# One weight split instead of four, a rope multiply moved from GpSimd to VectorE, and an earlier place for the modulation loads

## The chip, the cores and the metric

The kernel runs on one core of a Trainium2 chip. The metric is device time in microseconds (us) of one execution. The engines are TensorE (PE: matmuls into the PSUM memory), VectorE (DVE), ScalarE (ACT), GpSimd (POOL) and SyncE (SP, which here only issues transfers). Each engine works through its own queue of instructions in order; semaphores tie the queues together.

## What is computed

Two models in a row on one sequence of 512 tokens with 1024 channels, in float32. The first has four blocks, the second two, the first of these with attention and the other with a long convolution, each followed by an MLP. Cut to what matters here:

```python
def mixer_a(h, w_in, v_gain, w_s, b_s, w_out):        # blocks A0 and A3
    proj = h @ w_in                                   # 1024 -> 3 x 2048
    u, v, z = proj[..., :2048], rms_norm(proj[..., 2048:4096], v_gain), proj[..., 4096:]
    mixed = einsum('gij,bcjgd->bcigd', tril(w_s), v) + b_s
    return (u * mixed * silu(z)) @ w_out

def mixer_b(h, w_in, q_gain, k_gain, w_out):          # block B: 3 patterns x 8 heads of 128
    q = apply_partial_rotary(rms_norm(qkv[:, :, 0, g], q_gain[g]), cos, sin)
    k = apply_partial_rotary(rms_norm(qkv[:, :, 1, g], k_gain[g]), cos, sin)
    ...                                               # dilated window attention, merged by its log sums

def apply_partial_rotary(x, cos, sin):                # of the first 32 of 128 channels
    rot = concatenate([x1 * cos - x2 * sin, x2 * cos + x1 * sin])

mod_l = silu(c) @ w_mod[i] + b_mod[i]                 # second model: 6 x 1024 numbers per block
mod_c = silu(c_ctx) @ w_mod[i] + b_mod[i]
```

Block C is a mixer of causal means. The second model then has a differential attention D, an MLP M0, a hyena mixer H and an MLP M1. The vectors mod_l and mod_c are computed while A0 and A3 run, since nothing before the second model needs them.

## The kernel before

The blocks follow one another on the chip; by the profile's time they are A0 0 to 434 us, B 434 to 1144, C 1144 to 1470, A3 1470 to 1885, D 1885 to 2340, M0 2340 to 2716, H 2716 to 3010 and M1 3010 to 3387.

**Weights.** All weights come in 236 panels of 128 partitions x 2048 columns (1 MB each). SP loads panel p into one of three slots of `Wr` once PE has used panel p−3 (line 306). Matmuls work on a reduced format, so each weight and activation is written as a sum of a high and a low part, and a product is three matmuls (lines 504 to 506: high x high, low x high, high x low). ACT rounds `Wr` to the high part `Wh` (line 1178, 128x2048 at once); POOL forms the low part `Wl = Wr - Wh` (line 319, in four pieces of 512 columns, and only the last one signals `LO`). PE waits for `LO` at the start of a panel (`begin`). ACT and POOL do the split of panel p+2 at a fixed place in their work on panel p (`ahead`).

**Order.** Nothing is scheduled by a program: each engine's function writes its queue by hand, and numbered events on counting semaphores (`did`, `of`, `now`) give the waits. A moved line of the source is a moved instruction.

**Value stage of mixer A** (loop over n = 0 to 7, two tiles u per panel). PE makes a tile of v; ACT squares it and sums (line 1298, `ssA`); DVE copies it to `vA` (line 1846), after the second tile adds the sums (line 1850, 128x4), and then works on the modulation: `mod_use` multiplies a half panel of `w_mod` (`modw`, two buffers) by the two silu vectors and accumulates into `macc` and `szA` (lines 1831 and 1834, 128x512). In A0 there are two accumulators up to the fourth group of columns, in A3 one. After every second panel PE sums them over the partitions (line 640, `mod_sum`). ACT issues the loads of `modw` (line 1281), each waiting until DVE has used its buffer (`modr`); it does so one half panel ahead, between the squares.

**Query and key stage of mixer B** (four iterations i, in each three patterns g, query and key, two heads f: 12 tiles t in 6 panels). PE makes a tile and, for the one before, the sum of squares over the channels (line 695); ACT takes the root into `rs` (line 1353, two buffers), copies and squares; DVE's `rest` takes the reciprocal (line 1918), scales the tile into `QB` or `KB` (line 1923), and begins the rope on the first 32 partitions: a shuffle into a spare buffer (line 1930: `tmp` or `acc` in turn) and its product with the sine (line 1932). POOL multiplies the tile itself by the cosine (line 375) and adds the spare (line 378). On POOL the split of a panel stands behind the rope of the tile before.

Mixer D has a rope of its own on DVE, the helper `rope` (lines 1792 to 1800), with both products there.

Of the kernel before, what the change touches and what calls it, by code (L numbers as in the profile page):

```python
# [308 lines left out]
def pool_program(E, pool):  # L309
# [3 lines left out]
    def split(p):  # L313

        s = p % SLOTS
        pool.wait_ge(*HI.of(p))
        for c in range(0, 2048, 512):
            part = slice(c, c + 512)
            last = pool.tensor_tensor(E.Wl[:, s, part], E.Wr[:, s, part], E.Wh[:, s, part].bitcast(F32), ALU.subtract)  # L319
        last.then_inc(*LO.did(p))  # L320

    def ahead(*name):
        p = E.at[name] + 2
# [46 lines left out]
    def rope(i, t):  # L370
        g, qk, f = t // 4, t // 2 % 2, t % 2
        q = (E.KB if qk else E.QB)[0:32, g, f, :]
        spare = E.acc[0:32, :] if t % 2 else tmp[0:32, 3, :]
        pool.wait_ge(*V.of("B", "swap", i, t))
        pool.tensor_tensor(q, q, E.ropeB[:, 0, :], ALU.mult).then_inc(*G.did("B", "cos", i, t))
        pool.wait_ge(*G.of("B", "cos", i, t))
        pool.wait_ge(*V.of("B", "rp", i, t))
        pool.tensor_tensor(q, q, spare, ALU.add).then_inc(*G.did("B", "rope", i, t))

# [789 lines left out]
def act_program(E, act):  # L1169
# [96 lines left out]
    def mixer_a(L, j, before, y_before):  # L1266
        ssA = E.ssA
        if before:
            gate(before)
        else:  # L1270
            act.wait_ge(*X.of("PK"))
        act.dma_start(E.wsr, I["a_w_s"][j].rearrange("g i j -> i g j")).then_inc(*E.signals["ld_a"].did(L, "ws"))
        act.dma_start(E.bA[:].rearrange("p g n -> p (g n)"),
                      I["a_b_s"][j].rearrange("g i -> (g i)").partition_broadcast(P)).then_inc(*E.signals["ld_a"].did(L, "bs"))
        norm(L, E.Ah, before, summed=None if before else L)

        def mod_load(nb, kp):
            src = I["w_mod_2"][j].rearrange("(k p) n -> p k n", p=P)[:, 2 * kp:2 * kp + 2, nb * 512:nb * 512 + 512]
            if nb or kp >= 2:
                act.wait_ge(*V.of("modr", L, *((nb, kp - 2) if kp >= 2 else (nb - 1, kp + 2))))  # L1280
            act.dma_start(E.modw[:, kp % 2, :, :], src).then_inc(*MODW[kp % 2].did(L, nb, kp))

        for n in range(8):
            q = n % 2
            if n < 2:
                mod_load(0, 2 * n)
            if n == 0:
                mod_load(0, 1)
            for u in range(2):
                b = v_bank(n, u)  # L1290
                act.wait_ge(*T.of(L, "v", n, u))
                if n >= 2:
                    act.wait_ge(*V.of("ss", L, n - 2))
                for jj in range(2):
                    t = 2 * u + jj
                    if n + u:
                        act.wait_ge(*A.of(L, "vq", n if u else n - 1, (2 * u + jj - 2) % 4))
                    act.activation(sq[:, jj, 0:256], ps[b][:, jj * 256:(jj + 1) * 256] if n else ps[b + jj][:, 0:256], ACT.Square,
                                   accum_out=ssA[:, 4 + 4 * q + t:5 + 4 * q + t]).then_inc(*A.did(L, "vq", n, t))
                if n and u == 0:  # L1300
                    mod_load(n // 2, 2 * q + 1)
                elif 0 < n < 7:
                    mod_load((n + 1) // 2, 2 * (1 - q))
            ahead(L, "v", n)
        act.wait_ge(*V.of("ss", L, 7))
        act.activation(ssA[:, 12:16], ssA[:, 0:4], ACT.Sqrt, bias=eps[:, 0:1], scale=1.0 / AW).then_inc(*A.did(L, "vrms"))
        for half in range(2):
            for q in range(4 * half, 4 * half + 4):
                mod_load(q + 4, 0)
                mod_load(q + 4, 1)  # L1310
                for f in range(2):
                    act.wait_ge(*T.of(L, "z", q, f))
                    if q:
                        act.wait_ge(*V.of(L, "szr", q - 1, f))
                    elif f == 0:
                        act.wait_ge(*X.of("modsum", L, 3, 0 if j else 1))
                    act.activation(E.szA[:, f, :], ps[2 + f][:], ACT.Silu).then_inc(*A.did(L, "z", q, f))
                ahead(L, "z", q)
                if q == 7 and L == "A3":
                    load_context()  # L1320
                mod_load(q + 4, 2)
                mod_load(q + 4, 3)
                for f in range(2):
                    act.wait_ge(*V.of(L, "yu", q, f))
                    if q % 4 + f == 0:
                        if half or y_before:
                            act.wait_ge(*T.of(*((L, "o", 0, 7) if half else y_before)))
                    act.activation(Yh[:, (q % 4) * 2 + f, :], tmp[:, f, :], ACT.Copy).then_inc(*A.did(L, "yh", q, f))
                ahead(L, "u", q)
            if half and L == "A3":  # L1330
                act.wait_ge(*X.of("modsum", L, 11, 0))
                act.dma_start(E.ropeD[:], I["k_ropeD"]).then_inc(*E.signals["ld_r"].did(0))
                act.dma_start(E.PD[:, 0, 0:256], I["attn_lambda_2"][0].rearrange("a n -> (a n)").partition_broadcast(P)).then_inc(*E.signals["ld_r"].did(1))
            out(L, half, half == 1, x, before)
# [369 lines left out]
def dve_program(E, dve):  # L1704
# [12 lines left out]
    def pinned():  # L1717

        dve.sem_inc(E.pins, 1)
# [182 lines left out]
    def mixer_b():  # L1902
# [11 lines left out]
        def rest(i, t):  # L1914
            g, qk, f, r = t // 4, t // 2 % 2, t % 2, t % 2
            dst = (KB if qk else QB)[:, g, f, :]
            dve.wait_ge(*A.of("B", "sqrt", i, t))
            dve.reciprocal(rs[:, r, :], rs[:, r, :]).then_inc(*V.did())  # L1918
            dve.wait_ge(*V.now())
            dve.wait_ge(*A.of("B", "cp", i, t))  # L1920
            if i and t == 0:
                dve.wait_ge(*X.of("B", "end", i - 1))
            dve.scalar_tensor_tensor(dst, tmp[:, t % 3, :], pk(E, "b_k_gain" if qk else "b_q_gain", g), rs[:, r, :],
                                     ALU.mult, ALU.mult).then_inc(*V.did("B", "qk", i, t))
            dve.wait_ge(*V.of("B", "qk", i, t))
            if t >= 2:
                dve.wait_ge(*G.of("B", "rope", i, t - 2))
            swapped = (acc if r else tmp[:, 3, :])[0:32, :]
            pinned()
            dve.stream_shuffle(swapped, dst[0:32, :], SWAP).then_inc(*V.did("B", "swap", i, t))  # L1930
            dve.wait_ge(*V.of("B", "swap", i, t))
            dve.tensor_tensor(swapped, swapped, ropeB[:, 1, :], ALU.mult).then_inc(*V.did("B", "rp", i, t))

        def scores(i, u):
            hh, j = B_UNITS[u]
# [481 lines left out]
```

## Time and profile before

| | us |
|---|---|
| median of 3 runs (3387.80 to 3389.63) | 3388.09 |
| the profiled execution | 3388.09 |
| its span, from the first to the last instruction | 3386.3 |
| PE busy in it | 3201.2 (95%) |
| DVE busy | 1671.2 (49%) |
| POOL busy | 1564.2 (46%) |
| ACT busy | 1081.4 (32%) |

The mean granted clock of TensorE is 0.976 of full speed. A group in the rows below has the form: line, engine, operation, output and inputs by name, shapes, count, then busy time in us, mean ns of one, and the idle time of the engine before them with the work whose end released it. In a timeline the first number is the start from the beginning of the span and the second the duration (from the start of the first to the end of the last where "x4" joins several); brackets hold the idle time before it. The end of a matmul is modelled.

### The profile page before, as it was taken

To read this page: it belongs to the slowest core of one execution; us is meant where nothing else is said; L and a number is where in the kernel's file an instruction comes from. 1 tells how busy PE (TensorE), PEld (TensorE's weight loads), DVE (VectorE), ACT (ScalarE), POOL (GpSimd) and SP (SyncE) were. 2 spreads that over 40 slices of the span, in tenths; PEclk is the share of its full clock that TensorE was granted. 3 is DMA by queue.
4 is the path that set the end of the run, shared out by engine and by line. 5 is a ranking of instruction groups with operands and counts; after the bars stand their busy time and mean duration, and the time that the engine had idled before them with its cause. 6 is when DMAs were issued, how large, how long until landed. Compare 5 with 4: busy or idle time off the path is not lost.

```text
span 3386.3 us, 39299 instructions
## 1 busy us (share of the span) xinstructions
PE 3201.2 (95%) x16146; PEld 2636.2 (78%) x16146; DVE 1671.2 (49%) x2169; ACT 1081.4 (32%) x1423; POOL 1564.2 (46%) x1138
## 2 busy tenths in 40 slices
PE   6999999999999999999999799999999998889998
PEld 5988878787878788789887677766888676668886
DVE  5753474747373443535546466665222375741223
ACT  3221243333342332332212444444222332142221
POOL 3544475646473454444443411136554564445443
PEclk9999999999999999999999899999999999889998
DMA  4544421112121233345444111102233242023331
GB/s 143 172 162 139 146 98 64 63 63 66 60 75 51 87 100 89 98 135 177 149 150 134 59 42 38 50 30 95 90 98 100 75 160 89 14 69 93 100 100 62
DMA packets 278708, 320.03 MB, mean 95 GB/s; under 512 B 6771, under 2 KB 244994, under 8 KB 278339
## 3 DMA queue, kind: packets, MB, share of 16 engines
q1 hardware_dynamic: 239808, 245.38, 22.7%
q10 hardware_dynamic: 38722, 72.15, 6.3%
q8 instruction: 128, 2.10, 0.3%
q14 instruction: 50, 0.40, 0.0%
HBM read 311.22 MB, written 6.29 MB: 94 GB/s over the span
## 4 chain that ended last, share of the span: by engine, by line
PE 85%; DVE 8%; ACT 3%; issue 2%; POOL 1%; DMA 0%; ACTq 0%; SPq 0%; DVEq 0%; POOLq 0%
PE ps L504 24%; PE ps L505 24%; PE ps L506 24%; PE psx L935 2%; PE psx L712 1%; PE psx L695 1%; PE ps L739 1%; PE ps L967 1%; PE psx L504 1%; PE psx L505 1%; PE psx L506 1%; PE psx L673 1%; DVE PB L1941 1%; POOL Wl L319 1%; PE psx L640 1%
## 5 line engine op out<-in xcount | busy, mean ns | idle before, releaser
L319 POOL TENSOR_TENSOR Wl<-Wr,Wh 128x512 fp32r<-128x512 f32 x928 | 1276.3, 1406 | 1567.7 <-ACT Wh L1178 1567.7
L504 PE MATMUL ps<-Ah,Wh 128*128 128x512 f32 x2016 | 811.9, 403 | 31.8 <-DVE Al L1739 15.1
L506 PE MATMUL ps<-Ah,Wl 128*128 128x512 f32 x2016 | 789.2, 391 | 0.0
L505 PE MATMUL ps<-Al,Wh 128*128 128x512 f32 x2016 | 789.1, 391 | 0.0
L1178 ACT ACTIVATE Wh<-Wr 128x2048 fp32r<-128x2048 f32 x232 | 442.9, 1909 | 366.8 <-DMA Wr<-in_w_mlp_in_dram 110.2
L504 PEld LDWEIGHTS ps<-Ah,Wh 128*128 128x128 f32 x2016 | 381.1, 189 | 126.4 <-issue 39.2
L505 PEld LDWEIGHTS ps<-Al,Wh 128*128 128x128 f32 x2016 | 381.3, 189 | 86.2 <-issue 9.6
L506 PEld LDWEIGHTS ps<-Ah,Wl 128*128 128x128 f32 x2016 | 380.7, 189 | 80.8
L504 PE MATMUL ps<-Yh,Wh 128*128 128x512 f32 x1088 | 425.5, 391 | 1.7 <-DVE Yl L1790 1.7
L506 PE MATMUL ps<-Yh,Wl 128*128 128x512 f32 x1088 | 423.8, 389 | 0.0
L505 PE MATMUL ps<-Yl,Wh 128*128 128x512 f32 x1088 | 423.7, 389 | 0.0
L504 PE MATMUL ps<-Wh,Ah 128*128 128x256 f32 x960 | 278.3, 290 | 14.2 <-DVE Al L1739 11.8
L505 PE MATMUL ps<-Wl,Ah 128*128 128x256 f32 x960 | 273.8, 285 | 0.0
L506 PE MATMUL ps<-Wh,Al 128*128 128x256 f32 x960 | 273.7, 285 | 0.0
L504 PEld LDWEIGHTS ps<-Yh,Wh 128*128 128x128 f32 x1088 | 204.6, 188 | 44.5 <-DVE Yl L1790 2.2
L506 PEld LDWEIGHTS ps<-Yh,Wl 128*128 128x128 f32 x1088 | 204.4, 188 | 42.6
L505 PEld LDWEIGHTS ps<-Yl,Wh 128*128 128x128 f32 x1088 | 204.6, 188 | 42.0
L1834 DVE SCALAR_TENSOR_TENSOR macc<-modw,sc,macc 128x512 f32<-128x512 f32 x168 | 168.9, 1005 | 118.6 <-DMA modw<-in_w_mod_dram 112.1
L504 PEld LDWEIGHTS ps<-Wh,Ah 128*128 128x128 f32 x960 | 186.5, 194 | 16.9 <-issue 16.9
L505 PEld LDWEIGHTS ps<-Wl,Ah 128*128 128x128 f32 x960 | 186.6, 194 | 1.9 <-issue 1.9
L506 PEld LDWEIGHTS ps<-Wh,Al 128*128 128x128 f32 x960 | 186.4, 194 | 0.0
L1918 DVE RECIPROCAL rs<-rs 128x512 f32<-128x512 f32 x48 | 160.6, 3346 | 47.2 <-ACT rs L1353 47.1
(352 smaller groups left out, 3895.0 us busy)
## 6 DMA issues: line engine op xcount, KB each, us to landing
Wr<-in_a_w_in_dram SPq DMA_DIRECT2D x48, 1024.0 KB, 6.6
modw<-in_w_mod_dram ACTq DMA_DIRECT2D x96, 512.0 KB, 5.4
Wr<-in_b_w_in_dram SPq DMA_DIRECT2D x40, 1024.0 KB, 5.1
Wr<-in_w_mlp_in_dram SPq DMA_DIRECT2D x32, 1024.0 KB, 5.7
Wr<-in_w_mlp_out_dram SPq DMA_DIRECT2D x32, 1024.0 KB, 5.2
Wr<-in_a_w_out_dram SPq DMA_DIRECT2D x16, 1024.0 KB, 5.3
Wr<-in_c_w_in_dram SPq DMA_DIRECT2D x16, 1024.0 KB, 5.7
Wr<-in_attn_w_qkv_dram SPq DMA_DIRECT2D x12, 1024.0 KB, 5.1
```

The source lines that it names most:

```text
L319: last = pool.tensor_tensor(E.Wl[:, s, part], E.Wr[:, s, part], E.Wh[:, s, part].bitcast(F32), ALU.subtract)
L504: pe.matmul(o, ah, bh, start=first, stop=False)
L505: pe.matmul(o, ah, bl, start=False, stop=False)
L506: return pe.matmul(o, al, bh, start=False, stop=last)
L640: m = pe.matmul(psx[:, 1, c:c + 1], t[:, r * P:(r + 1) * P], ones[:, 0:1], start=True, stop=True)
L673: m = pe.matmul(psx[:, 2 * f, t * P:(t + 1) * P], E.vst[:, f, t * P:(t + 1) * P], E.wsT[:, q, :], start=True, stop=True)
L695: pe.matmul(psx[:, 2 + r, :], ones[:], sq[:, r, :], start=True, stop=True).then_inc(*X.did("B", "ssq", i, t))
L712: m = pe.matmul(psf[:, pos * P:(pos + c) * P], QB[:, g, hh, j * P:(j + 1) * P], KB[:, g, hh, t * P:(t + c) * P], start=True, stop=True)
L935: m = pe.matmul(psf[:, c:c + k1 - k0], q[64 * r:64 * r + 64, h, j * P:(j + 1) * P], k[64 * r:64 * r + 64, h, k0:k1], start=True, stop=True)
L1178: act.activation(E.Wh[:, s, :], E.Wr[:, s, :], ACT.Copy).then_inc(*HI.did(p))
L1834: dve.scalar_tensor_tensor(t, w, E.sc2[:, k, who:who + 1], t, ALU.mult, ALU.add).then_inc(*V.did("mac", L, nb, who, k))
L1918: dve.reciprocal(rs[:, r, :], rs[:, r, :]).then_inc(*V.did())
```

## The change

It has three parts.

1. POOL splits a panel by one subtraction of 128x2048 instead of four of 128x512: 928 instructions become 232. `LO` is signalled by it, as before by the last of the four.
2. In mixer B the product with the cosine is DVE's. `rest` calls the helper `rope`, which shuffles, multiplies the spare by the sine, multiplies the tile in place by the cosine, and signals `rp` after the latter. POOL only adds, after `rp`. 48 multiplies of 32x512 change the engine.
3. In the value stage of mixer A, ACT issues both half-panel loads of n at the top of the loop's body, that is right behind the high split of panel n+1 and ahead of the squares of n. The second load there waits for DVE's use of its buffer by the last half panel of n−1.

```diff
@@ pool_program, split
-        for c in range(0, 2048, 512):
-            part = slice(c, c + 512)
-            last = pool.tensor_tensor(E.Wl[:, s, part], E.Wr[:, s, part], E.Wh[:, s, part].bitcast(F32), ALU.subtract)
-        last.then_inc(*LO.did(p))
+        pool.tensor_tensor(E.Wl[:, s, :], E.Wr[:, s, :], E.Wh[:, s, :].bitcast(F32), ALU.subtract).then_inc(*LO.did(p))
@@ pool_program, rope
-        pool.wait_ge(*V.of("B", "swap", i, t))
-        pool.tensor_tensor(q, q, E.ropeB[:, 0, :], ALU.mult).then_inc(*G.did("B", "cos", i, t))
-        pool.wait_ge(*G.of("B", "cos", i, t))
         pool.wait_ge(*V.of("B", "rp", i, t))
         pool.tensor_tensor(q, q, spare, ALU.add).then_inc(*G.did("B", "rope", i, t))
@@ act_program, mixer_a
         for n in range(8):
             q = n % 2
-            if n < 2:
-                mod_load(0, 2 * n)
-            if n == 0:
-                mod_load(0, 1)
+            mod_load(n // 2, 2 * q)
+            mod_load(n // 2, 2 * q + 1)
             for u in range(2):
...
-                if n and u == 0:
-                    mod_load(n // 2, 2 * q + 1)
-                elif 0 < n < 7:
-                    mod_load((n + 1) // 2, 2 * (1 - q))
             ahead(L, "v", n)
@@ dve_program, mixer_b, rest
-            swapped = (acc if r else tmp[:, 3, :])[0:32, :]
-            pinned()
-            dve.stream_shuffle(swapped, dst[0:32, :], SWAP).then_inc(*V.did("B", "swap", i, t))
-            dve.wait_ge(*V.of("B", "swap", i, t))
-            dve.tensor_tensor(swapped, swapped, ropeB[:, 1, :], ALU.mult).then_inc(*V.did("B", "rp", i, t))
+            rope(dst[0:32, :], ropeB, acc if r else tmp[:, 3, :], ("B", "rp", i, t))
```

The order of POOL in the query and key stage of mixer B, between two splits (`Wl` from `Wr` and `Wh`), before and then after:

```order
L319 TENSOR_TENSOR Wl<-Wr,Wh 128x512 [waits hi]
L319 TENSOR_TENSOR Wl<-Wr,Wh 128x512 x3
L375 TENSOR_TENSOR KB<-KB,ropeB 32x512 [waits dve]
L378 TENSOR_TENSOR KB<-KB,tmp 32x512 [waits dve,pool]
L375 TENSOR_TENSOR KB<-KB,ropeB 32x512 [waits dve]
```

```order
L372 TENSOR_TENSOR QB<-QB,tmp 32x512 [waits dve]
L372 TENSOR_TENSOR QB<-QB,acc 32x512 [waits dve]
L317 TENSOR_TENSOR Wl<-Wr,Wh 128x2048 [waits hi]
```

Line 319 is 317 after the change and line 378 is 372; the four pieces are one, and the multiplies by `ropeB` are gone from POOL.

The order of DVE in the same stage, two tiles t, before and then after (lines 1918 and 1923 are 1906 and 1911 after the change, 1930 and 1932 are the helper's 1784 and 1786):

```order
L1918 RECIPROCAL rs<-rs 128x512 [waits act,dve]
L1923 SCALAR_TENSOR_TENSOR QB<-tmp,PK,rs 128x512 [waits act,dve]
L1930 STREAM_SHUFFLE tmp<-QB 32x512 [waits dve]
L1932 TENSOR_TENSOR tmp<-tmp,ropeB 32x512 [waits dve]
L1918 RECIPROCAL rs<-rs 128x512 [waits act]
L1923 SCALAR_TENSOR_TENSOR QB<-tmp,PK,rs 128x512 [waits act,dve]
L1930 STREAM_SHUFFLE acc<-QB 32x512 [waits dve]
L1932 TENSOR_TENSOR acc<-acc,ropeB 32x512 [waits dve]
```

```order
L1906 RECIPROCAL rs<-rs 128x512 [waits act,dve]
L1911 SCALAR_TENSOR_TENSOR QB<-tmp,PK,rs 128x512 [waits act,dve]
L1784 STREAM_SHUFFLE tmp<-QB 32x512 [waits dve]
L1786 TENSOR_TENSOR tmp<-tmp,ropeB 32x512 [waits dve]
L1787 TENSOR_TENSOR QB<-QB,ropeB 32x512
L1906 RECIPROCAL rs<-rs 128x512 [waits act]
L1911 SCALAR_TENSOR_TENSOR QB<-tmp,PK,rs 128x512 [waits act,dve]
L1784 STREAM_SHUFFLE acc<-QB 32x512 [waits dve]
L1786 TENSOR_TENSOR acc<-acc,ropeB 32x512 [waits dve]
L1787 TENSOR_TENSOR QB<-QB,ropeB 32x512
```

There is one 32x512 multiply more per tile, behind the sine product and ahead of the next reciprocal.

The order of ACT in the value stage of mixer A, over one panel n (`Wh` from `Wr` is the high split, `sq,ssA` from `ps` a square), before and then after:

```order
L1178 ACTIVATE Wh<-Wr 128x2048 [waits raw0]
L1298 ACTIVATE sq,ssA<-ps 128x256 [waits act,dve,tile]
L1298 ACTIVATE sq,ssA<-ps 128x256 [waits act]
L1281 DMA modw<-in_w_mod_dram 128x2x512 [waits dve]
L1298 ACTIVATE sq,ssA<-ps 128x256 [waits act,dve,tile]
L1298 ACTIVATE sq,ssA<-ps 128x256 [waits act]
L1281 DMA modw<-in_w_mod_dram 128x2x512 [waits dve]
L1178 ACTIVATE Wh<-Wr 128x2048 [waits raw1]
```

```order
L1172 ACTIVATE Wh<-Wr 128x2048 [waits raw0]
L1275 DMA modw<-in_w_mod_dram 128x2x512 [waits dve] x2
L1290 ACTIVATE sq,ssA<-ps 128x256 [waits act,dve,tile]
L1290 ACTIVATE sq,ssA<-ps 128x256 [waits act]
L1290 ACTIVATE sq,ssA<-ps 128x256 [waits act,dve,tile]
L1290 ACTIVATE sq,ssA<-ps 128x256 [waits act]
L1172 ACTIVATE Wh<-Wr 128x2048 [waits raw1]
```

Both loads stand ahead of the first square, where the one before stood behind it.

## Rows read from the trace of the kernel before

**Rows 1.** Page: busy times, and shares of the chain that ended last.
```profile
PE 3201.2 (95%) x16146; PEld 2636.2 (78%) x16146; DVE 1671.2 (49%) x2169; ACT 1081.4 (32%) x1423; POOL 1564.2 (46%) x1138
...
PE 85%; DVE 8%; ACT 3%; issue 2%; POOL 1%; DMA 0%; ACTq 0%; SPq 0%; DVEq 0%; POOLq 0%
```

**Rows 2.** Waits of PE on POOL in mixer C: us in total, times, longest.
```profile
PE ps L504 <- POOL Wl L319: 5.1, 4, 3.3
```

**Rows 3.** Groups: the weight split on POOL.
```profile
L319 POOL TENSOR_TENSOR Wl<-Wr,Wh 128x512 fp32r<-128x512 f32 x928 | 1276.3, 1406 | 1567.7 <-ACT Wh L1178 1567.7
```

**Rows 4.** Timeline of POOL with DVE quiet: four pieces, one 256-wide, one 512-wide.
```profile
2406.46 5.03 POOL L319 TENSOR_TENSOR Wl<-Wr,Wh 128x512 fp32r<-128x512 f32 x4 [6.28 <-ACT Wh L1178]
...
1871.95 0.74 POOL L330 TENSOR_TENSOR Ul<-tmp,Uh 128x256 fp32r<-128x256 f32 x1 [1.30 <-ACT tmp L1212]
...
2991.73 1.26 POOL L395 TENSOR_TENSOR x<-x,tmp 128x512 f32<-128x512 f32 x1
```

**Rows 5.** Timeline of A0's value stage, second tile of a panel and on.
```profile
94.07 0.38 ACT L1298 ACTIVATE sq<-ps 128x256 f32<-128x256 f32 x1 [4.92 <-PE ps L506]
...
95.69 0.15 DVE L1850 TENSOR_TENSOR ssA<-ssA 128x4 f32<-128x4 f32 x1
...
96.42 0.74 DVE L1834 SCALAR_TENSOR_TENSOR szA<-modw,sc,szA 128x512 f32<-128x512 f32 x1
96.79 6.33 POOL L319 TENSOR_TENSOR Wl<-Wr,Wh 128x512 fp32r<-128x512 f32 x4 [4.88 <-ACT Wh L1178]
97.08 1.78 DVE L1834 SCALAR_TENSOR_TENSOR macc<-modw,sc,macc 128x512 f32<-128x512 f32 x1
...
98.79 1.77 DVE L1834 SCALAR_TENSOR_TENSOR szA<-modw,sc,szA 128x512 f32<-128x512 f32 x1
...
99.83 0.38 ACT L1298 ACTIVATE sq<-ps 128x256 f32<-128x256 f32 x1 [3.12 <-PE ps L506]
...
100.59 0.37 ACTq L1281 DMA_DIRECT2D modw<-in_w_mod_dram  x1
...
100.61 1.05 PE L640 MATMUL psx<-ones,szA 128*128 128x1 f32 x8
```

**Rows 6.** Groups of DVE in mixer B, query and key stage.
```profile
L1918 DVE RECIPROCAL rs<-rs 128x512 f32<-128x512 f32 x48 | 160.6, 3346 | 47.2 <-ACT rs L1353 47.1
L1923 DVE SCALAR_TENSOR_TENSOR QB<-tmp,PK,rs 128x512 f32<-128x512 f32 x24 | 27.7, 1154 | 0.9
...
L1932 DVE TENSOR_TENSOR tmp<-tmp,ropeB 32x512 f32<-32x512 f32 x24 | 17.0, 709 | 0.8
```

**Rows 7.** Timeline of mixer B, one tile on PE, DVE and POOL.
```profile
641.48 1.02 PE L695 MATMUL psx<-sq,ones 128*128 128x512 f32 x2
...
643.26 3.35 DVE L1918 RECIPROCAL rs<-rs 128x512 f32<-128x512 f32 x1
...
645.71 5.99 POOL L319 TENSOR_TENSOR Wl<-Wr,Wh 128x512 fp32r<-128x512 f32 x4
...
647.80 0.72 DVE L1930 STREAM_SHUFFLE tmp<-QB 32x512 f32<-32x512 f32 x1
647.83 1.02 PE L695 MATMUL psx<-sq,ones 128*128 128x512 f32 x2
```

**Rows 8.** Timeline of mixer B: a split, and the load behind PE's panel.
```profile
684.16 5.98 POOL L319 TENSOR_TENSOR Wl<-Wr,Wh 128x512 fp32r<-128x512 f32 x4
...
692.96 0.37 SPq L306 DMA_DIRECT2D Wr<-in_b_w_in_dram  x1
```

**Rows 9.** Waits of PE on DVE's attention weights in mixer D.
```profile
PE ps L946 <- DVE PD L2141: 5.6, 5, 3.1
```

**Rows 10.** Timeline of mixer D: a split and the 128x2 negation.
```profile
2044.43 5.45 POOL L319 TENSOR_TENSOR Wl<-Wr,Wh 128x512 fp32r<-128x512 f32 x4 [17.77 <-ACT Wh L1178]
...
2046.00 0.95 DVE L2126 TENSOR_SCALAR stD<-stD 128x2 f32<-128x2 f32 x1
```

**Rows 11.** Timeline of mixer C: PE's longest wait for a split.
```profile
1399.27 0.80 PE L504 MATMUL ps<-Ah,Wh 128*128 128x512 f32 x1 [3.25 <-POOL Wl L319]
```

## The prediction, made before the changed kernel ran

> **What bounds the kernel now.** The profiled execution took 3388.09 us, its span is 3386.3, so 1.8 lie outside it; the median of the three runs is the same 3388.09, and the sum below is made against it. First the busy line and the chain [rows 1]: TensorE (PE) is busy 95% of the span and 85% of the chain that ended last; VectorE (DVE) stands in it with 8%, GpSimd (POOL) with 1%, so the change, which touches only POOL, DVE and ScalarE (ACT), can win what PE waits for them and lose by making PE wait more. Then the waits of PE: all waits on the weight split are 5.1 us, in mixer C [rows 2]. That is the most that a faster split can give back directly. In mixer B and in the value stage of mixer A PE hardly waits; so there the question is how far behind the others are from making it wait. For that I read the timelines of single stretches.
>
> **How POOL and DVE share.** In the groups a 128x512 split takes 1406 ns as a mean over 928 [rows 3]. Four in a row took 5.03 us with nothing of DVE beside them, 1.26 each, and 5.99 and 6.33 beside DVE work [rows 4, 5, 7]. DVE shows the counterpart: the multiply-add at line 1834 takes 0.74 us at 96.42, and 1.78 and 1.77 once the split that began at 96.79 runs [rows 5]. The extra 1.03 us is the wait for the POOL instruction under way: the delayed ones end together with the 512-wide pieces. RECIPROCAL keeps its 3.35 us beside a split [rows 7], so only instructions that read two SBUF tensors, and in mixer D the 128x2 TENSOR_SCALAR, 0.95 us [rows 10], pay. So today DVE gets a turn after each piece, four times per panel; with one 2048-wide instruction it gets none until the end.
> How long is that instruction? A 256-wide POOL subtraction takes 0.74, a 512-wide operation 1.26 [rows 4]: 0.52 per 256 elements and 0.22 fixed, hence 0.22 + 8 x 0.52 = 4.4 us; upper end four pieces back to back, 5.03; lower end, if all fixed parts were free, 4.2. I take 4.4, of which DVE is locked out for about 4.3. (The Trainium skill, GPSIMD Engine Reference, section "Elementwise — side-by-side cycle accounting", has 4497 ns for a 2048-element fp32 tensor_tensor; by it the hold is the same within 0.1 us, and no trace row here shows that width.)
> Whether the lock lasts for a whole long instruction the rows can't tell, since none is longer than 1.8 us; what they show is that it lasts for a whole 512-wide one. (The Trainium skill, SBUF — State Buffer, section "Who interferes with whom", says a DVE instruction with two SBUF inputs contends with a GpSimd instruction that reads SBUF, and calls the shared port pair an exclusive lock under which the loser is blocked, not slowed; by that rule the lock is the 4.3 us of the forecast. Rival 1 is the case where it is wrong.)
>
> **Part 1: one split for four, with part 3, the loads, in mixer A0.** The rows are one panel pair of the value stage [rows 5]. PE finishes a tile at 94.05 (ACT's squares at 94.07 are released by it). DVE adds ssA at 95.69, runs two multiply-adds, the split starts at 96.79, and the last two are stretched to 98.86 and 100.56. PE's modulation sums (L640) come next: that of macc first, that of szA at 100.61, which is 0.05 after the DVE result. No slack. Now the split goes from 96.79 to 101.2. The third multiply-add ends there, the fourth at 102.0: 1.4 us later than 100.56, and PE pays it. Part 3 adds to it: before, the half-panel load at 100.59 stood behind the squares of 99.83; now ACT waits for DVE's use of the buffer (100.56, with the split 102.0) and issues for 0.37 before it may start those squares, 1.2 to 2.5 us later. DVE's copies and the multiply-adds after them move by as much, and the next ssA add, which begins 1.1 us before its split (95.69 against 96.79), falls behind the start of it. Then all four multiply-adds follow the hold: 101.2 + 0.15 + 4 x 0.70 = 104.2 against 100.56, 3.6 us per sum. The sums stand after every second panel and at the first z panel, four times: 4 x 1.4 = 5 at the low end, 4 x 4.5 = 18 if the landing of the later loads is added; I take 4 x 3.6 = **+14**. What is queued behind the waiting load on ACT is the squares and then the weight copy Wh of the next panel, whose reader is POOL; it has 4.88 us of idle before the split [rows 5], which covers it. In A3 one multiply-add chain runs instead of two, so half of DVE's load: 0. The weight loads of SP and the instructions of the other stages don't move. The bytes are the same.
>
> **Part 2: the cosine multiply moves to DVE, in mixer B.** Per tile PE takes 6.35 us (its row sums of squares, L695, begin at 641.48 and 647.83 [rows 7]). DVE now: reciprocal 3.35, scale 0.75 when undisturbed (mean of its group 1.15), shuffle 0.72, sine multiply 0.71 [rows 6, 7]: with the pauses between them 5.66, and its idle before the reciprocal is 47.2 us over 48, 1.0 per tile [rows 6]. New: one more two-input multiply of 32x512 per tile. The nearest row is the sine multiply, 0.71 as a mean; about 0.6 without the launch that overlaps, up to 1.7 if it falls on a POOL instruction. Sum 6.3 per tile: by itself it just fits in 6.35. But every second tile holds a split. POOL now waits for DVE's rope, adds (1.26 to 1.3, as the 512-wide addition of [rows 4]), and begins the split 1.3 us after the reciprocal; it holds until +5.7. DVE wants its scale at +3.4 and is held 2.3. A pair of tiles then costs DVE 2 x 6.3 + 2.3 = 14.9 against PE's 12.7: it falls behind by 2.15 (with the pauses counted exactly) in each of six panels of an iteration. Since the split stands behind the rope add on POOL, it falls behind with it. The cover: the split of 684.16 ends at 690.14 and its panel starts at 692.77 (PE is done with the panel before it when SP's load at 692.96 is released; PE's own start is 0.2 earlier, since its end is modelled) [rows 8], 2.6 us of slack; the shorter split adds 1.5 and the cosine that leaves POOL 1.3 to 1.8, together 5.6. The fifth split of an iteration stands behind four pairs, 4 x 2.15 = 8.6, and the next behind five, 10.8: stalls of 3.0 to 5.2 per iteration, I take 3.75 x 4 = **+15** (0 if the cover is larger by a pair or two; 30 if the lag reaches the two rs buffers, which one DVE reciprocal empties at a time).
> What I cost at nothing: the POOL add alone is hidden behind the reciprocal.
>
> **The other stages.** D: nine splits; in six the 128x2 negation (2046.00, 0.95 us beside a 512-wide piece) falls inside one [rows 10]; it is then held to the end of it, about 1.95 more, and passes on through ACT's exponent and DVE's PD to PE, which already waits for PD 5.6 us in five waits [rows 9]. Its slack there is 0.5 to 1.8 us by the place, so 3 x 1.1 + 1.4 + 2 x 0.5 = 5.7, I take **+5** (2 to 7). C: the 5.1 us of waits on the split [rows 2], such as 3.25 at 1399.27 [rows 11], shrink by up to 6.33 − 4.4 = 1.9 each, since the splits there are as long as the one in [rows 5]: 3.25 keeps 1.4, the other three (5.1 − 3.25 = 1.85 together) go, 3.7 in all, of which I take **−3** (0 to −5). The post norms of D, M0, H, which have two-input DVE work on the path, 0.5 each, and the ends of H and of the context norm: **+2**. The z and u loops of A, M0, M1 have slack for a 4.4 us split that was 5 to 6.3: 0.
> Sum 14 + 15 + 5 − 3 + 2 = +33, hence **3421 us**.
>
> **Rivals.**
> R1, the other side: a long POOL instruction lets DVE in between its elements or in turns, so that DVE's extra per instruction stays the 1.03 us of today. For it: no row shows a hold over 1.3 us. Against: within 512 columns nothing is let in. Then A0's and D's terms fall away, a pair in B lags by 2 x 6.3 + 1.03 − 12.7 = 0.95, 4.7 in five pairs, which the 5.6 of cover take, and C's 5.1 come home: 3388 − 5 = 3383. It decides from a hold of under 2 us, since then the scale at +3.4 isn't met.
> R2, the cover in B is enough: if the lag per pair is under 5.6/5 = 1.1, for example since DVE's later start moves the scale out of the split, B pays 0. A0 and D, C and the posts remain: 14 + 5 − 3 + 2 = +18, with A0 at its low end +9: about 3401.
> R3, DVE becomes the bound in B: once the lag fills the buffers, all 2.15 of each of 24 pairs are paid, 52 instead of 15: 3458, or 3455 with the first pair of each iteration free.
> That the change doesn't do what it says is out: in the order of both programs 928 instructions become 232 and 48 cosines move.
>
> **How the numbers follow.** Forecast as summed 0.62, R2 0.20, R3 0.08, R1 0.10. What the measurement can tell from no change is 0.2%, 7 us. R1 gives −5 to −7, so it is split: 0.05 faster, 0.05 the same; of R2 0.02 end within 7 us. The rest is slower: 0.88. Range 3394 to 3442: low, A0 at 5, B at 0, D at 3, C at −5 (3393); high, A0 at 18, B at 30, D at 7, C at 0 (3445), each a little inward since the ends don't fall together. The forecast's own range is 3405 to 3442. About 0.2 is left out, R3 and R1 mostly.
>
> **What the profile after would show.** Step 1: the split as 232 of 4.4 us; multiply-adds of line 1834 at 4 to 5 us beside those of 0.74. Step 2: PE waiting at L640 for macc or szA in A0, some 14 us; ACT's squares in A0 released by DVE, not PE. Step 3: in B no idle of DVE before the reciprocal, the scale at 3 us in every second tile, and PE waiting for Wl in the last panels of each of four iterations, not in the first. Step 4: PE's wait for PD in D at 10 us, those for Wl in C gone. Wrong it would be if DVE's longest two-input operation stayed under 2 us (R1), if PE's waits in B came evenly on every panel or on psx (R3), or if the loads alone explained A0.

## The result, and the profile after

The changed kernel takes 3440.14 us (median of 4 runs, 3437.16 to 3442.24) against 3387.95 (4 runs) of the kernel before on the same chip: ratio 1.0152, 95% interval 1.0135 to 1.017. It is slower by 52 us, or 46 to 58. The forecast was 3421, 19 us too low, inside its range of 3394 to 3442. The profiled execution of the changed kernel took 3443.41 us, so its trace shows some 3 us more loss than the median.

The page of the changed kernel, its busy times, its chain and its split (in the last line x232 is the number of instructions, then busy us and mean ns):

```profile
span 3441.3 us, 38555 instructions
...
PE 3227.9 (94%) x16146; PEld 2654.4 (77%) x16146; DVE 1839.7 (53%) x2217; ACT 1081.2 (31%) x1423; POOL 1286.7 (37%) x394
...
PE 75%; DVE 17%; ACT 3%; issue 3%; POOL 1%; DMA 1%; ACTq 0%; DVEq 0%; SPq 0%; POOLq 0%
...
L317 POOL TENSOR_TENSOR Wl<-Wr,Wh 128x2048 fp32r<-128x2048 f32 x232 | 1073.5, 4630 | 1745.4 <-ACT Wh L1172 1745.4
```

POOL's busy time fell from 1564 to 1287 us [rows 1], and the split is cheaper: 4.63 us for one of 2048 against 5.03 to 6.33 for four pieces [rows 4, 5]. DVE's share of the chain that ended last doubled, from 8% [rows 1] to 17%. And the same 16146 matmuls are busy for 3227.9 us instead of 3201.2: of the 55.0 us by which the span grew, 26.7 are longer matmuls and only 28.3 are idle time of PE. Most of the new idle time stands at waits that were forecast (us in total, times, longest):

```profile
PE ps L498 <- POOL Wl L317: 17.2, 11, 2.4
PE psx L634 <- DVE macc L1822: 14.9, 5, 3.6
...
PE ps L940 <- DVE PD L2125: 6.7, 7, 3.1
```

The first was 5.1 [rows 2] and the last 5.6 [rows 9]; the wait for macc at the modulation sums was 1.6 in one wait.

PE runs the same instructions in the same order in both kernels (but for the useless matmuls of one run below, which are left out), so the start of each in the one trace less its start in the other tells stage by stage where the time goes. For this and for the runs below, in us against the kernel before (each from the one profiled execution of a kernel, so the last column differs a little from its median; the ratios below are to the kernel before as it ran on the same chip, 3387.26 to 3390.20 us):

| kernel | A0 | B | C | A3 | D | M0 | H | M1 | all |
|---|---|---|---|---|---|---|---|---|---|
| changed | 28.7 | 22.2 | −3.1 | 0.1 | 6.1 | 2.2 | −0.9 | −0.4 | 54.9 |
| part 1 alone (split) | 14.7 | 21.4 | −2.8 | 1.5 | 1.9 | 2.2 | −1.0 | −0.5 | 37.3 |
| part 2 alone (rope) | −1.3 | 12.3 | −2.8 | 0.1 | 0.1 | 1.5 | 0.4 | 1.8 | 12.1 |
| part 3 alone (loads) | 6.3 | −0.4 | −3.0 | 1.4 | 4.4 | 0.0 | 0.5 | 1.3 | 10.5 |
| parts 1 and 3 | 28.4 | 22.3 | −2.3 | 0.5 | 2.0 | 2.1 | −1.1 | −0.5 | 51.5 |
| parts 2 and 3 | 6.8 | 9.3 | −2.4 | −0.4 | 0.3 | 0.0 | 0.2 | 1.1 | 14.8 |
| changed, two pieces of 1024 | 24.2 | 24.7 | −3.4 | 0.9 | 0.4 | 1.7 | −1.2 | 2.0 | 49.2 |
| changed, PE kept busy in A0 | 17.5 | 21.6 | −2.3 | 0.8 | 6.0 | 2.2 | −0.8 | −0.4 | 44.6 |
| changed, split first in B | 28.5 | 0.6 | −2.3 | 0.0 | 6.6 | 2.3 | −0.8 | −0.5 | 34.3 |
| one piece in C, H, M1 only | −0.4 | −0.3 | −2.1 | −0.1 | 4.7 | 0.5 | 0.9 | −0.2 | 3.0 |
| both places treated | 0.3 | 0.1 | −2.2 | 0.8 | −1.9 | 2.3 | −1.1 | 2.1 | 0.5 |

A0 and B are the loss. How much such a table scatters without a cause is seen in C and D: C is 2 to 3 us earlier in every kernel, also where nothing in C was changed, and D is later by 4.4 and 4.7 in two kernels whose D is the one before. All rows are taken against one trace of the kernel before, so a slow stretch in that trace shows in every row.

**A0.** The timeline of the changed kernel at the second modulation sum (start, duration; in brackets the idle time before and what ended it), ACT, DVE, POOL and PE:

```profile
98.49 0.39 ACT L1290 ACTIVATE sq<-ps 128x256 f32<-128x256 f32 x1 [6.67 <-DVE szA L1822]
...
103.42 0.15 DVE L1838 TENSOR_TENSOR ssA<-ssA 128x4 f32<-128x4 f32 x1
103.43 4.59 POOL L317 TENSOR_TENSOR Wl<-Wr,Wh 128x2048 fp32r<-128x2048 f32 x1 [6.67 <-ACT Wh L1172]
103.49 5.07 DVE L1822 SCALAR_TENSOR_TENSOR macc<-modw,sc,macc 128x512 f32<-128x512 f32 x1
108.48 0.74 DVE L1822 SCALAR_TENSOR_TENSOR szA<-modw,sc,szA 128x512 f32<-128x512 f32 x1
...
109.94 1.87 PE L634 MATMUL psx<-ones,macc 128*128 128x1 f32 x8 [3.52 <-DVE macc L1822]
111.67 1.84 PE L634 MATMUL psx<-ones,szA 128*128 128x1 f32 x8
```

This is the same place as [rows 5]. A DVE instruction is called held below when it has been issued and takes longer than by itself, up to the end of the POOL instruction beside it. The squares are released by DVE's szA, through the load in front of them, and no longer by PE. DVE's ssA add has slipped to the start of the split, so the first of the four multiply-adds takes 5.07 us instead of 0.74 and ends with the split, and the other three follow it. PE stands still for 3.52 us. The eight sums of szA, 1.05 us in [rows 5], then take 1.84. The windows behind the sum (us, PE's busy time and instructions, those of the other engines, granted clock as a share of full speed, DMA) show why:

```profile
109.00:112.00 3.00, 2.06 (x10) 2.06 (x10) 1.55 (x3) 0.84 (x4) 0.00 (x0) 0.50 0.16 13
112.00:118.00 6.00, 6.00 (x29) 6.00 (x29) 2.96 (x6) 0.00 (x0) 0.00 (x0) 0.50 0.22 81
```

The granted clock is 0.50, the 1.2 GHz level, behind the pause up to 118, where it was 1.00 ahead of it. In the kernel before it stays at 1.00, the 2.4 GHz level, over the same sum:

```profile
99.00:104.00 5.00, 4.97 (x43) 4.88 (x42) 4.79 (x7) 0.84 (x4) 4.12 (x3) 1.00 0.58 184
```

PE has four such waits in A0, of 3.6, 3.5, 3.5 and 3.0 us, where it had none:

```profile
PE psx L634 <- DVE macc L1822: 13.6, 4, 3.6
```

The difference of the PE starts shows both parts of the cost. At the first matmul of the four sums it grows by 3.8, 3.7, 3.7 and 3.1 us, and over the matmuls that follow, at the low level, by 3.1, 4.0, 3.0 and 4.5: 14.3 and 14.6 (ahead of the first sum the changed kernel was 0.2 early). So a stall of 3.0 to 3.6 us costs as much again in slow matmuls.

**B.** The end of the query and key stage of the second iteration, DVE, POOL and PE:

```profile
712.56 3.33 DVE L1906 RECIPROCAL rs<-rs 128x512 f32<-128x512 f32 x1
...
727.56 3.33 DVE L1906 RECIPROCAL rs<-rs 128x512 f32<-128x512 f32 x1
727.71 1.29 POOL L372 TENSOR_TENSOR QB<-QB,acc 32x512 f32<-32x512 f32 x1 [5.02 <-DVE QB L1787]
728.97 4.54 POOL L317 TENSOR_TENSOR Wl<-Wr,Wh 128x2048 fp32r<-128x2048 f32 x1
730.93 3.13 DVE L1911 SCALAR_TENSOR_TENSOR KB<-tmp,PK,rs 128x512 f32<-128x512 f32 x1
733.57 0.58 PE L498 MATMUL ps<-Wh,Ah 128*128 128x256 f32 x1 [2.37 <-POOL Wl L317]
...
735.64 0.67 DVE L1787 TENSOR_TENSOR KB<-KB,ropeB 32x512 f32<-32x512 f32 x1
```

The split starts 1.4 us after the reciprocal, the scale is held 2.4 us and takes 3.13 instead of 0.75. DVE has no pause ahead of its reciprocals any more, so a pair of tiles takes 15.0 us (712.56 to 727.56) against PE's 12.7. PE waits for `Wl` 14.6 us of the 17.2 here:

```profile
PE ps L498 <- POOL Wl L317: 14.6, 8, 2.4
```

These are two waits in each of the four iterations, at the two panels of the value tiles that follow the six of query and key; their splits are the fifth and sixth of the iteration. Behind the wait that ends at 733.57 and behind the one that ends at 1071.43 the clock falls, and the matmuls take 1.5 us more each time; behind the other six it stays at 1.00. The window behind the first of these, and one behind a wait of the same length that ends at 902.19:

```profile
733.00:738.00 5.00, 4.43 (x25) 4.43 (x26) 4.77 (x6) 1.68 (x1) 2.12 (x3) 0.66 0.54 186
...
902.00:907.00 5.00, 4.81 (x40) 4.82 (x41) 4.77 (x6) 1.91 (x1) 2.11 (x3) 1.00 0.46 160
```

### The profile page after: what moved, and what is told of

Its sections match the earlier page's. It is cut to its first block, busy times and chain, and to the rows that moved or that the text cites. A ratio compares the mean times of both kernels' runs of the same rounds, so it can differ in the third digit from the quotient of the medians.

```text
span 3441.3 us, 38555 instructions
## 1 busy us (share of the span) xinstructions
PE 3227.9 (94%) x16146; PEld 2654.4 (77%) x16146; DVE 1839.7 (53%) x2217; ACT 1081.2 (31%) x1423; POOL 1286.7 (37%) x394
## 3 DMA queue, kind: packets, MB, share of 16 engines
q1 hardware_dynamic: 239808, 245.38, 22.2%
## 4 chain that ended last, share of the span: by engine, by line
PE 75%; DVE 17%; ACT 3%; issue 3%; POOL 1%; DMA 1%; ACTq 0%; DVEq 0%; SPq 0%; POOLq 0%
PE ps L498 21%; PE ps L500 21%; PE ps L499 21%; DVE rs L1906 3%; PE psx L929 2%; PE psx L706 1%; DVE macc L1822 1%; PE ps L961 1%; PE ps L733 1%; PE psx L498 1%; PE psx L499 1%; PE psx L500 1%; DVE KB L1911 1%; PE psx L634 1%; DVE QB L1911 1%
## 5 line engine op out<-in xcount | busy, mean ns | idle before, releaser
L317 POOL TENSOR_TENSOR Wl<-Wr,Wh 128x2048 fp32r<-128x2048 f32 x232 | 1073.5, 4630 | 1745.4 <-ACT Wh L1172 1745.4
L498 PE MATMUL ps<-Ah,Wh 128*128 128x512 f32 x2016 | 812.2, 403 | 28.5 <-DVE Al L1727 15.1
L498 PE MATMUL ps<-Wh,Ah 128*128 128x256 f32 x960 | 281.7, 293 | 29.9 <-POOL Wl L317 14.6
L1822 DVE SCALAR_TENSOR_TENSOR macc<-modw,sc,macc 128x512 f32<-128x512 f32 x168 | 176.1, 1048 | 124.3 <-DMA modw<-in_w_mod_dram 118.1
L2179 DVE TENSOR_TENSOR tmp<-tmp 128x512 f32<-128x512 f32 x64 | 105.9, 1655 | 156.1 <-ACT tmp L1596 156.1
```

Source lines behind the costliest of these rows:

```text
L317: pool.tensor_tensor(E.Wl[:, s, :], E.Wr[:, s, :], E.Wh[:, s, :].bitcast(F32), ALU.subtract).then_inc(*LO.did(p))
L498: pe.matmul(o, ah, bh, start=first, stop=False)
L1822: dve.scalar_tensor_tensor(t, w, E.sc2[:, k, who:who + 1], t, ALU.mult, ALU.add).then_inc(*V.did("mac", L, nb, who, k))
L2179: dve.tensor_tensor(t, t, t, ALU.mult).then_inc(*V.did(L, "sqr", iq, c))
```

## The experiments

The three parts apart first: each alone, then two of them together.

**Part 1 alone.** Only the `split` of the diff, rope and loads as before.

> Part 1 alone: one 2048-wide split per panel; rope and loads as before. Whole-instruction hold (my theory): A0's last two multiply-adds are held 1.4 us longer, so PE waits about 1.4 us at each of four modulation sums, plus up to 3 us each at the low clock level, 6 to 18; B: a pair of tiles costs DVE 2 x 5.66 + 2.3 = 13.6 against 12.7, lag 0.9 per pair, under its cover, 0 to 3; C -3, D +6, the rest +1: 3398 to 3413. Rival, that the split by itself costs little and the rope or the loads carry the loss: under 3393.

Measured 3428.36, ratio 1.0119 (1.0103 to 1.0136): 41 us, more than either theory's number. A0 is 14.7, within the 6 to 18: PE has three waits there, of 2.3, 2.3 and 1.8 us, and behind each the granted clock is 0.50 and the matmuls take 2.6 to 3.3 us more. The miss is B, 21.4 where 0 to 3 was expected:

```profile
696.80 1.79 POOL L372 TENSOR_TENSOR KB<-KB,ropeB 32x512 f32<-32x512 f32 x1 [2.53 <-DVE acc L1927]
...
697.36 3.33 DVE L1915 RECIPROCAL rs<-rs 128x512 f32<-128x512 f32 x1
698.66 1.30 POOL L375 TENSOR_TENSOR KB<-KB,acc 32x512 f32<-32x512 f32 x1
699.93 4.53 POOL L317 TENSOR_TENSOR Wl<-Wr,Wh 128x2048 fp32r<-128x2048 f32 x1
700.73 4.29 DVE L1920 SCALAR_TENSOR_TENSOR QB<-tmp,PK,rs 128x512 f32<-128x512 f32 x1
```

With the cosine still on POOL the split starts 2.6 us after the reciprocal instead of 1.4, and holds the scale 3.5 us instead of 2.4. What DVE saves by not having the multiply (2 x 0.67 a pair) it loses in the hold: 2 x 5.66 + 3.5, 14.9 us a pair again. I had taken the hold of 2.3 over from the changed kernel, where the split stands elsewhere.

**Part 2 alone.** Only `rest` and POOL's `rope` of the diff.

> Part 2 alone: the cosine multiply on DVE, the split in four pieces, loads as before. My theory: DVE has 1.0 us of idle per tile and takes 0.68 of it; beside pieces of 512 an instruction is held 1.03 at most, about one to two per pair, so the pair costs 12.7 + 0 to 2 and the lag stays within the cover: 3387 to 3393, B's change within 0 to 5. Rival, that the rope alone makes DVE the bound of B: B by itself +22, so 3410.

Measured 3399.76, ratio 1.0036 (1.0023 to 1.0049), 12 us slower, above the 3387 to 3393 of my theory and below its rival's 3410. In B, 12.3. Beside the four pieces the scale now takes 1.19 and the cosine product at 517.80 takes 1.74, held by the last piece, which ends at 519.0; the groups show it as a mean:

```profile
513.03 5.97 POOL L319 TENSOR_TENSOR Wl<-Wr,Wh 128x512 fp32r<-128x512 f32 x4
515.00 1.19 DVE L1920 SCALAR_TENSOR_TENSOR QB<-tmp,PK,rs 128x512 f32<-128x512 f32 x1
...
517.80 1.74 DVE L1796 TENSOR_TENSOR QB<-QB,ropeB 32x512 f32<-32x512 f32 x1
...
L1796 DVE TENSOR_TENSOR KB<-KB,ropeB 32x512 f32<-32x512 f32 x24 | 33.5, 1398 | 0.0
L1796 DVE TENSOR_TENSOR QB<-QB,ropeB 32x512 f32<-32x512 f32 x24 | 24.8, 1034 | 0.0
```

A pair is 14.15 us, between my two bounds, but the cover didn't last: PE waits for `Wl` in the first iteration twice and in the others once, 1.2 to 1.5 us each.

**Part 3 alone.** Only the loads of the diff.

> Part 3 alone: both half-panel loads ahead of the squares in mixer A; split and rope as before. My theory: in A0 the squares of the first tile wait for DVE's last multiply-add (100.56 to 101.0 instead of 99.83), 1.2 us, and with 0.05 us of slack at the modulation sum part of it reaches PE: 0 to 8 with the clock, 3388 to 3396. Rival, that the loads make all of A0's loss: +28, 3416.

Measured 3396.26, ratio 1.0028 (1.0018 to 1.0037), 9 us slower, just above my range. In A0, 6.3, all of it at the first modulation sum: a wait of 3.5 and the slow matmuls behind it. Of the rest, 4.4 are D's, which this kernel doesn't touch.

```diff
-            if n < 2:
-                mod_load(0, 2 * n)
...
+            mod_load(n // 2, 2 * q)
+            mod_load(n // 2, 2 * q + 1)
...
```

**Parts 1 and 3.**

> Parts 1 and 3, no rope. If the two act on each other in A0 (the later ssA add falls behind the start of the split) A0 is +28 as in the changed kernel and more than the sum of the two runs alone; B, C, D as in part 1 alone: 3388 + 28 + 0 to 3 - 3 + 6 + 1 = 3420 to 3423. If they don't act on each other, it is the sum of the two runs alone.

Measured 3436.29, ratio 1.0145 (1.0129 to 1.016). A0 is 28.4, as in the changed kernel, and 7 more than the 14.7 and 6.3 of the two alone: they act on each other, as the ssA row above shows. The total missed its 3420 to 3423 by B, which needs no rope to lose 22.

**Parts 2 and 3**, the split in four pieces.

> Parts 2 and 3 with the split in four pieces of 512 as before. If the parts meet only through the split, it is the sum of the two runs alone: A0 +6, B +12, total 3388 + 18 to 22, 3404 to 3411. If part 3 or part 2 needs the long piece to cost anything beyond its own, the same; if they act on each other without it, above 3415.

Measured 3404.9, ratio 1.0044 (1.003 to 1.0057): 15 us slower. The time is in the range, but 15 is less than the 18 to 22 that I had added up; the kernel before stood at 3390.20 here. A0 is 6.8 and B 9.3, where the two alone add up to 5.0 and 11.9: without the long piece the other two don't add to each other's cost beyond the scatter of the table.

**Two pieces of 1024**, all three parts:

```diff
-        pool.tensor_tensor(E.Wl[:, s, :], E.Wr[:, s, :], E.Wh[:, s, :].bitcast(F32), ALU.subtract).then_inc(*LO.did(p))
+        for c in range(0, 2048, 1024):
+            part = slice(c, c + 1024)
+            last = pool.tensor_tensor(E.Wl[:, s, part], E.Wr[:, s, part], E.Wh[:, s, part].bitcast(F32), ALU.subtract)
+        last.then_inc(*LO.did(p))
```

> All three parts, but the split in two pieces of 1024 columns (hold some 2.2 us instead of 4.3). Hold theory: a held DVE instruction takes at most 0.7 + 2.3 = 3 us; the pair in B costs 12.7 + about 1.4 instead of + 2.2, so B pays 10 to 18 of its 22; A0 15 to 24 of its 28; the total lies between the run of four pieces with both other parts (unmeasured, some +20 as the sum of the two runs alone) and +52: 3412 to 3430. Rival, that only the number of POOL instructions or their start matters: 3440, as with one piece.

Measured 3436.46, ratio 1.0137 (1.0123 to 1.015). The total missed its 3412 to 3430. A0, 24.2, is a little better than with one piece, and B, 24.7, isn't. In B half the width didn't halve the hold:

```profile
708.04 3.33 DVE L1909 RECIPROCAL rs<-rs 128x512 f32<-128x512 f32 x1
...
709.43 4.68 POOL L319 TENSOR_TENSOR Wl<-Wr,Wh 128x1024 fp32r<-128x1024 f32 x2
711.41 3.27 DVE L1914 SCALAR_TENSOR_TENSOR QB<-tmp,PK,rs 128x512 f32<-128x512 f32 x1
```

The first piece of 2.3 us runs out at 711.8, 0.4 us after DVE issues its scale, and DVE doesn't get in there but behind the second piece, at 714.1. It is so in all 24 places of B: the scale is issued 0.3 to 0.4 us before the end of the first piece and takes 3.2 to 3.3 us. In part 2 alone DVE did get in between pieces of 512, with 0.54 us between its start and the next piece's (515.00 and 515.54), and in the kernel before a scale issued 0.34 us before the end of a piece (at 646.65) takes 0.94, so the lead alone doesn't decide it. Why it lost the gap here stays open.

In A0 of the same run DVE does get in between the two pieces. There each of two multiply-adds in a row is held by one piece, 2.2 and 2.1 us beyond the 0.75, which is together what one piece of 2048 holds:

```profile
103.36 5.76 POOL L319 TENSOR_TENSOR Wl<-Wr,Wh 128x1024 fp32r<-128x1024 f32 x2 [6.08 <-ACT Wh L1175]
...
104.02 2.90 DVE L1825 SCALAR_TENSOR_TENSOR szA<-modw,sc,szA 128x512 f32<-128x512 f32 x1
106.84 2.82 DVE L1825 SCALAR_TENSOR_TENSOR macc<-modw,sc,macc 128x512 f32<-128x512 f32 x1
```

PE's waits for macc there are 13.1 us in four, for 13.6 with one piece.

**PE kept busy in A0.** The changed kernel with work of no use in front of each of A0's first four modulation sums; its results go into columns that nothing reads.

```diff
+            if p is not None and j == 0:
+                for _ in range(30):
+                    pe.matmul(psx[:, 1, 128:384], Ah[:, 0, 0:P], part(E.Wh, p, 0, 0, 256, KD), start=True, stop=True)
             for who in whos:
                 pe.wait_ge(*V.of("mac", L, nb, who))
```

> The changed kernel with 30 matmuls of 128x256 of no use on PE (3.6 us at the high clock level) in front of each of A0's first four modulation sums, into columns of the bank that nothing reads. They fill the time in which PE waited for macc. Theory A, that 12.8 of A0's 28.7 us are matmuls at the low level after each of these waits: A0's loss falls to about 16 to 18, the total to 3427 to 3431, and the granted clock behind the sums stays at 1.00. Theory B, that the extra 3 us behind each sum is DVE's or ACT's further lag: PE's start of the next tile moves by nothing, total 3438 to 3443.

Measured 3432.34, ratio 1.012 (1.0106 to 1.0134), 8 us less than the changed kernel and 1 above theory A's range; A0 is at 17.5 instead of 28.7, inside its 16 to 18. The second sum again, with the same DVE row, the useless matmuls, the sums behind them, and the two windows:

```profile
102.04 5.11 DVE L1825 SCALAR_TENSOR_TENSOR macc<-modw,sc,macc 128x512 f32<-128x512 f32 x1
...
104.80 3.76 PE L631 MATMUL psx<-Wh,Ah 128*128 128x256 f32 x30
108.53 1.05 PE L637 MATMUL psx<-ones,macc 128*128 128x1 f32 x8
```

```profile
104.00:112.00 8.00, 8.00 (x69) 7.83 (x68) 6.52 (x8) 0.84 (x4) 2.60 (x1) 1.00 0.34 104
112.00:118.00 6.00, 6.00 (x53) 6.00 (x52) 2.17 (x6) 1.63 (x5) 0.00 (x0) 1.00 0.10 29
```

PE comes to the sum as late as before (DVE is held all the same), but here the clock stays at 1.00 and the eight sums take 1.05. So it is at the second and the fourth sum. Behind the first and the third it still fell, though for less, and cost 1.6 and 1.4 us; a window behind the third:

```profile
139.00:143.00 4.00, 4.00 (x23) 4.00 (x23) 2.87 (x6) 0.15 (x2) 0.00 (x0) 0.57 0.38 124
```

That part of theory A, the clock at 1.00 behind all sums, missed, and its 12.8 was too little: by the steps above the slow matmuls are 14.6. Theory B is out: DVE's lag is unchanged and 11.2 us went away. Of the 17.5 left, 14.9 are the stalls themselves, now filled, and 2.9 the slow matmuls behind two sums, less 0.3 by which the kernel was ahead of the first. (The Trainium skill, TensorE: Matmul & The Clock Gate, section "Part 1: The HAM clock gate", has PE run at 1.2 GHz when idle and at 2.4 when busy, with nothing between. The traces here agree on the two levels, 0.50 and 1.00; a window at 0.57 or 0.66 is a mean over both. At the second sum the trace agrees on idle and busy too, with 0.50 behind a pause of 3.52 us and 1.00 where the pause was filled, but at the third sum the clock fell with no pause of PE ahead of it, behind 30 useless matmuls and 16 sums of one column.)

**Split first in B.** The changed kernel with POOL's queue turned round in the query and key stage:

```diff
-                        if t:
-                            rope(i, t - 1)
                         if f == 0:
+                            if t:
+                                pool.wait_ge(*V.of("B", "rp", i, t - 1))
                             ahead("B", "qk", i, g, qk)
+                        if t:
+                            rope(i, t - 1)
```

> The changed kernel with the POOL queue of mixer B's query and key stage turned round: a panel's split starts as soon as the last rope product of DVE is done, and the rope addition stands behind it. The split then covers DVE's reciprocal (3.35 us), which it doesn't hold up, and overlaps the scale by 1.1 us instead of 2.4 to 3.1. Theory of the hold and its phase: pair 12.7 + 1.1, lag under 1.1 per pair and a split 1.3 us earlier: B's loss falls from 22 to 0 to 8, total 3418 to 3427. Rival, that the extra multiply or the mere width binds B: B stays at 18 to 24, 3436 to 3442.

Measured 3419.74, ratio 1.0085 (1.007 to 1.0101), in the range: 20 us less than the changed kernel, all of it in B, which falls from 22.2 to 0.6. No wait of PE for `Wl` is left there. Width, multiply and number of instructions are the same; what changed is that the split starts 1.3 us earlier, under the reciprocal, and the addition comes behind it. A pair of tiles takes 13.8 us, as expected (12.7 + 1.1), instead of 15.0. DVE and POOL in its timeline:

```profile
702.95 3.33 DVE L1908 RECIPROCAL rs<-rs 128x512 f32<-128x512 f32 x1
703.10 4.60 POOL L317 TENSOR_TENSOR Wl<-Wr,Wh 128x2048 fp32r<-128x2048 f32 x1 [5.02 <-DVE KB L1789]
706.32 1.94 DVE L1913 SCALAR_TENSOR_TENSOR QB<-tmp,PK,rs 128x512 f32<-128x512 f32 x1
```

The split begins 0.15 us into the reciprocal, and the scale takes 1.94 instead of 3.13. This is the run that settles B: neither the long piece nor the multiply costs B its 22 us as such, the hold does, by where the split falls.

**One piece in C, H and M1 only**, all else as before:

```diff
+        stage = next(name[0] for name, at in E.at.items() if at == p)
+        step = 2048 if stage in ("C", "H", "M1") else 512
...
```

> The kernel before, with the split in one piece only for the panels of C, H and M1, where the one-piece runs showed PE no later or earlier (C about -3, H -1, M1 -0.4); all else as before. Expected 3383 to 3387, that is 1 to 4 us faster, near what can be told apart. If C's gain is an accident of the clock and not of the shorter split, 3388.

Measured 3390.96, ratio 1.0 (0.9991 to 1.0009): no gain that shows, and one over 3 us is ruled out. C's PE starts are 2.1 earlier in the trace, as in kernels with an unchanged C, so the table's −2 to −3 is no proof of a gain there.

**Both places treated:** rope on DVE with the split first in B, one piece everywhere but in A0, loads as before.

> The kernel before with the rope multiply on DVE and the split in one piece, as changed, but with both places of loss treated: in A0 the split stays in four pieces and the loads stand as before; in B the split goes ahead of POOL's rope addition, as soon as DVE's last rope product is done. If all of the loss sits in these two places, A0 is at 0 and B at 0 to 2, C -2 to -3, M0 +2, D 0 to +6: 3386 to 3394. Rival, that the one-piece split costs also elsewhere: above 3396.

Measured 3391.12, ratio 1.0002 (0.9993 to 1.0011), inside 3386 to 3394. So the 52 us sit in the two places; elsewhere the one-piece split changes the total by less than 4 us either way. M0 is 2.1 to 2.3 later in every kernel with the one piece in it and 0.0 to 1.5 in those with four, so a small cost there is possible. No version beat the kernel before: PE is busy for 95% of its span and POOL stands in its chain with 1% [rows 1], so the 277 us of busy time that the change saves POOL had next to nothing to give.

## Why the prediction was right or wrong

- **The hold.** As forecast. A DVE instruction with two SBUF inputs is held to the end of a 2048-wide one: 5.07, 5.11, 4.29 us for 0.74. Rival 1, that DVE gets in all the same, fell by these rows. The duration was estimated 4.4 and is 4.63, still below the upper end of 5.03.
- **A0, forecast +14, measured 28.7.** The mechanism is the one written down, with the ssA add falling to the start of the split, and the stalls at the sums are 14.3 in four steps against the 4 x 3.6. The step that failed is the price of a stall: I charged PE for the pause alone. The matmuls behind each pause run at the low clock level, 14.6 us in all; filling the pauses took 11.2 back. Part 3's share was seen: with the long piece it turns 14.7 into 28.4, alone it costs 6.3.
- **B, forecast +15, measured 22.2.** The pair of 14.9 us and the waits for the fifth and sixth split of each iteration came as said, 14.6 us of waits for `Wl`. All idle time of PE grew by 15.7 in B; the other 6.5 are longer matmuls. Two falls of the clock behind waits make 3 of them, the rest isn't traced to a place, and no run filled B's pauses. In the run with the split first the waits and the longer matmuls are both gone. Not seen was how the two parts trade: I counted the multiply as an addition, and part 1 alone loses 21.4 without it, since the split then starts later and holds longer.
- **D, forecast +5, measured 6.1, for another reason.** The 128x2 negation is held (longest 3.03 against 0.96; durations in ns as least, median, greatest), in six places as forecast, but PE's wait for PD rose by only 1.1, 6.7 for 5.6, not to the 10 that the prediction named; all idle time of PE in D rose by 1.5.

```profile
L2110 DVE TENSOR_SCALAR stD<-stD x32: 168/169/3034, 1995.4 to 2294.7; 128x2 f32<-128x2 f32 x32
```

  The other 4 to 5 us are longer matmuls, nearly all at D's end, where PE has the same pause in both kernels (3.12 and 3.13 us). First the changed kernel, then the one before:

```profile
2306.00:2316.00 10.00, 10.00 (x31) 6.90 (x30) 1.29 (x2) 2.37 (x3) 2.51 (x2) 0.61 0.28 86
```

```profile
2257.00:2263.00 6.00, 6.00 (x31) 4.63 (x30) 1.29 (x2) 2.37 (x3) 2.54 (x2) 1.00 0.42 111
```

  The same 31 matmuls took 10 us at 0.61 and 6 at 1.00. Two kernels with an unchanged D show this too (4.4, 4.7 in the table), others don't (0.1, 0.3). With both places treated D has the long split too and is 1.9 earlier. Here the number came out by luck and the step didn't hold.
- **C, forecast −3, measured −3.1.** Also not proven: PE's wait for `Wl` there fell from 5.1 to 2.2 (it was to be gone), its idle time in C by 2.0, and yet kernels with C unchanged came out as early, and the kernel that had the one piece in C gained nothing overall.
- **The rest, +2 forecast; 2.2 in M0, −1.3 in H and M1, 0.1 in A3.** The sum of 1 can't be told from 2 by these traces.
- **The rivals.** R2, that B's cover is enough, and R3, that all 24 pairs are paid, are both out by the waits: 8 waits of at most 2.4. R3's total (3455 to 3458) lies a little nearer to the measured time than the forecast, yet its mechanism isn't there: the lag is paid at two panels per iteration.

The forecast was a sum of waits, +33, and in the profiled execution PE's idle time grew by 28.3 us: as forecast in A0 and B, and by 1.5 for 5 in D. The term that was missing is 26.7 us of longer matmuls. The total stayed inside its range because the range was wide, not because it held this term.

## What to carry to other kernels

Merging POOL instructions saves their fixed parts, but it turned short holds of DVE into one as long as the instruction; put such a long one under DVE work that it doesn't hold (here a reciprocal of 3.3 us: B's loss went from 22 to 0.6 by that alone), or leave it in pieces. Before moving an instruction between the two engines, look at what starts earlier or later by it: the cosine multiply cost next to nothing beside the long split and 12 us beside the short pieces. And price a new stall of PE by its length plus the slow matmuls that may stand behind it: in A0 3.0 to 4.5 us more for each pause of 3.0 to 3.6, in B nothing or 1.5 for pauses of 1.0 to 2.4.

## What the runs showed of the hardware

- Behind a 3.5 us pause of PE the granted clock fell from 1.00 to 0.50, and so it did behind pauses of 1.8 to 2.3 us in A0 of part 1 alone; behind six of the eight pauses in B, of 1.0 to 2.4 us, it stayed at 1.00. 30 useless matmuls in the pause kept it at 1.00 at two sums of four and shortened the fall at the other two. The forecast had no term for it.
- Between two POOL pieces of 1024 DVE didn't get its turn in B, though its scale had been issued 0.4 us before the first ended; in A0, where a multiply-add had waited over 2 us, it did, and between pieces of 512 too. What decides this is open; it wasn't tried further.
- Even kernels with the same instructions in a stage differ there by 2 to 5 us in a trace, through the clock behind a pause that is there in all of them (D's end). Terms of that size can't be read off one profiled execution.
